# A two-layer encoder trunk: attention steps placed half a weight block later among the projections

## The edit

In the order of the steps, for each attention group g, `turn(g)` and `scores(g+1)` stand between the halves of a block and no longer ahead of it, and `scale(g+1)` and `apply(g)` stand behind the block and no longer between its halves. The eight filler products before the first `turn` of a layer are gone. The first 1 MB chunk of weights comes in two transfers with a semaphore each, and the split of the first piece waits for the first one only.

```diff
@@ -182,14 +182,17 @@
     else:
         last = (do("quart0", "wo1") + do("quart1", "wo1") + do("token0", "rms2") + do("quart2", "wo1") + do("quart3", "wo1")
                 + do("ahead", "w1") + do("evac", "wo1"))
+    def over(n, g, *after):
+
+        return (do("half0", n) + nxt(g) + [x for kind, key in after for x in do(kind, key)] + do("half1", n) + do("evac", n)
+                + apply(g))
+
     return (first + blk("bkv") + do("half0", "bq") + do("sums", "bks") + do("roots", "bks") + do("half1", "bq")
-            + do("spread", "bks") + do("evac", "bq") + do("norm", "bks") + blk("cq", *do("sums", "bqs"), *do("roots", "bqs"), *attend(0),
-                                                                       *do("scale", 0))
-            + do("warm", 8) + nxt(0) + blk("ck", *do("sums", "cqs"), *do("roots", "cqs"), *apply(0))
-            + nxt(1) + blk("cv", *do("sums", "cks"), *do("roots", "cks"), *apply(1))
-            + do("spread", "cks") + do("norm", "cks") + nxt(2) + blk("gB0", *apply(2)) + nxt(3) + blk("gB1", *apply(3))
-            + nxt(4) + blk("B0", *apply(4)) + blk("B1") + nxt(5) + blk("gC0", *apply(5))
-            + nxt(6) + blk("gC1", *apply(6)) + nxt(7) + blk("gA0", *apply(7)) + blk("C0")
+            + do("spread", "bks") + do("evac", "bq") + do("norm", "bks")
+            + blk("cq", *do("sums", "bqs"), *do("roots", "bqs"), *attend(0), *do("scale", 0))
+            + over("ck", 0, ("sums", "cqs"), ("roots", "cqs")) + over("cv", 1, ("sums", "cks"), ("roots", "cks"))
+            + do("spread", "cks") + do("norm", "cks") + over("gB0", 2) + over("gB1", 3) + over("B0", 4) + blk("B1")
+            + over("gC0", 5) + over("gC1", 6) + over("gA0", 7) + blk("C0")
             + do("lnmean", "lnmean") + blk("C1") + do("sums", "ln") + do("roots", "ln")
             + blk("gA1", *do("spread", "ln"), *do("norm", "ln")) + blk("A0") + blk("A1") + blk("wo0") + last)
 
@@ -334,6 +337,7 @@
 
 
         raw_loaded = [sem(f"raw_loaded{i}") for i in range(NRAW)]
+        first_loaded = sem("first_loaded")
         hi_ready, lo_ready, piece_used = sem("hi_ready"), sem("lo_ready"), sem("piece_used")
         par_loaded, con_loaded, tab_loaded = sem("par_loaded"), sem("con_loaded"), sem("tab_loaded")
         x_loaded = [sem(f"x_loaded{i}") for i in range(2)]
@@ -459,8 +463,13 @@
                 l = key[0] if src not in ("ffn_w1", "ffn_w3", "ffn_w2") else 0
                 rows = CHUNK // ncol
                 for k in range(k0, k0 + nk, rows):
-                    load_chunk(c, slot_view(c, rows), weight_view(src, l, k, rows, c0, ncol),
-                               2 * (c - NRAW) + 2 if c >= NRAW else None)
+                    if c == 0:
+                        sp.dma_start(slot_view(0, rows)[:, 0:rows // 2], weight_view(src, l, k, rows // 2, c0, ncol)).then_inc(first_loaded, 16)
+                        sp.dma_start(slot_view(0, rows)[:, rows // 2:rows],
+                                     weight_view(src, l, k + rows // 2, rows // 2, c0, ncol)).then_inc(raw_loaded[0], 16)
+                    else:
+                        load_chunk(c, slot_view(c, rows), weight_view(src, l, k, rows, c0, ncol),
+                                   2 * (c - NRAW) + 2 if c >= NRAW else None)
                     c += 1
                     if c == 1:
                         load_x(1)
@@ -612,7 +621,9 @@
 
             def split_hi(p, slot, chunk, chunk_turn, used):
 
-                if p % 2 == 0:
+                if p == 0:
+                    sc.wait_ge(first_loaded, 16)
+                elif p % 2 == 0 or p == 1:
                     sc.wait_ge(raw_loaded[chunk % NRAW], 16 * chunk_turn + 16)
                 if used is not None:
                     sc.wait_ge(piece_used, used)
```

## The program it belongs to

```python
for layer in range(2):                      # x: 256 tokens x 1024, float32
    h = rmsnorm(x, attn_norm_g[layer])
    z = h @ w_in[layer]                     # columns: conv GLU | window q,k,v | neighbourhood q,k,v | 3 gates
    y_a = conv_mixer(...)                   # GLU, depthwise conv of width 31, LayerNorm, swish, projection
    y_b = window_attention(...) @ wb_w_out  # 8 heads, QK norm, relative bias, one sink logit a head
    y_c = neighbourhood_attention(...) @ na_w_out   # 8 heads, QK norm, 2-D relative bias
    x = x + (sig(g_A)*y_A + sig(g_B)*y_B + sig(g_C)*y_C) @ w_o[layer]
    hf = rmsnorm(x, ffn_norm_g[layer])
    # layer 0: dense SwiGLU of width 2816; layer 1: top 2 of 8 SwiGLU experts of width 3584
    x = x + (swiglu(hf) if layer == 0 else moe_swiglu(hf))
```

## Where the time went without the edit

| | before |
|---|---|
| median of 3 runs | 1679.88 (1677.42 to 1680.11) |
| profiled execution | 1680.16, its span 1678.2, mean granted clock 0.996 |
| TensorE busy (PE) | 1662.0, 99% of the span |
| VectorE, ScalarE busy | 1417.1 (84%), 1204.3 (72%) |
| chain of waits that ended last | PE 95%, DVE 3%, DMA 1%, ACT 1% |
| TensorE idle in 0 to 712 (both mixers, dense FFN) | 2.9 at the start, 0.9 before L1538, 0.8 before L1624, 0.6 elsewhere |
| matmuls of 256 columns in the chain | 0.12 each, so 2.9 for a piece of 24 |
| `apply` of one group on TensorE (L1616) | 1.09 |
| `scores` of one group on TensorE (L1585) | 1.14 |
| copying the block cv out on ScalarE (L721, L722) | 0.60 and 0.59 |
| sigmoid of a gate block on ScalarE (L731) | 1.57, behind a table load of 1.28 |

### Profiler output for the unedited kernel

How to read it: one execution, slowest core, us unless ns; L and a number is a source line. 1 busy time by engine, 2 the same in 40 slices (tenths; PEclk the granted TensorE clock), 3 DMA queues, 4 the chain that set the end, 5 groups by cost and what they waited for, 6 DMA issues and landing times.

```text
span 1678.2 us, 27840 instructions
## 1 busy us (share of the span) xinstructions
PE 1662.0 (99%) x10056; PEld 1473.2 (88%) x10056; DVE 1417.1 (84%) x1670; ACT 1204.3 (72%) x1505; POOL 78.3 (5%) x105
## 2 busy tenths in 40 slices
PE   9999999999999999999999999999999999999997
PEld 9989999999999999988888888888888888888886
DVE  7898876556678896789999999899999999899898
ACT  5587665434557875478888888888888888888785
POOL 0231000000002100040000000000000000000100
PEclk9999999999999999999999999999999999999999
DMA  8659554564645444499999999999999999999994
GB/s 295 199 181 384 161 175 165 188 196 162 195 153 152 137 156 163 151 349 394 373 382 393 354 398 387 358 406 380 353 410 372 361 404 372 377 397 362 392 404 173
DMA packets 163420, 493.63 MB, mean 294 GB/s; under 512 B 8608, under 2 KB 13008, under 8 KB 163344
## 3 DMA queue, kind: packets, MB, share of 16 engines
q1 hardware_dynamic: 156656, 471.28, 76.3%
q0 software_dynamic: 6576, 21.23, 4.0%
q10 hardware_dynamic: 112, 0.08, 0.0%
HBM read 475.23 MB, written 17.32 MB: 293 GB/s over the span
## 4 chain that ended last, share of the span: by engine, by line
PE 95%; DVE 3%; DMA 1%; ACT 1%; issue 1%; DVEq 0%; ACTq 0%; SPq 0%
PE bank L1443 30%; PE bank L1445 29%; PE bank L1444 29%; PE bank L1751 1%; PE bank L1585 1%; PE bank L1616 1%; DMA raw<-in_moe_w 1%; PE bank L1601 1%; PE bank L1554 1%; PE bank L1698 1%; DVE wlo L933 1%; PE bank L1571 0%; PE bank L1739 0%; DVE gates L1363 0%; PE bank L1538 0%
## 5 line engine op out<-in xcount | busy, mean ns | idle before, releaser
L933 DVE TENSOR_TENSOR wlo<-raw,whi 128x1024 fp32r<-128x1024 f32 x878 | 1045.5, 1221 | 199.1 <-ACT whi L620 111.8
L780 ACT ACTIVATE whi<-raw 128x1024 fp32r<-128x1024 f32 x672 | 705.9, 1062 | 156.4 <-PE bank L1445 145.0
L1443 PE MATMUL bank<-whi,act 128*128 128x512 f32 x1344 | 527.2, 392 | 1.4 <-DVE wlo L933 0.8
L1445 PE MATMUL bank<-whi,act 128*128 128x512 f32 x1344 | 523.6, 390 | 0.0
L1444 PE MATMUL bank<-wlo,act 128*128 128x512 f32 x1344 | 523.0, 389 | 0.0
L1443 PEld LDWEIGHTS bank<-whi,act 128*128 128x128 f32 x1344 | 252.3, 188 | 53.4 <-DVE wlo L933 1.9
L1445 PEld LDWEIGHTS bank<-whi,act 128*128 128x128 f32 x1344 | 252.2, 188 | 53.2
L1444 PEld LDWEIGHTS bank<-wlo,act 128*128 128x128 f32 x1344 | 252.4, 188 | 51.4
L620 ACT ACTIVATE whi<-raw 128x1024 fp32r<-128x1024 f32 x206 | 213.1, 1055 | 94.7 <-PE bank L1445 92.7
L1443 PE MATMUL bank<-hhi,whi 128*128 128x256 f32 x896 | 258.8, 289 | 0.0
L1444 PE MATMUL bank<-hlo,whi 128*128 128x256 f32 x896 | 254.5, 284 | 0.0
(11 more groups left out here) (214 smaller groups left out, 1088.2 us busy)
## 6 DMA issues: line engine op xcount, KB each, us to landing
raw<-in_moe_w SPq DMA_DIRECT2D x336, 1024.0 KB, 8.0
raw<-in_w_in SPq DMA_DIRECT2D x50, 1024.0 KB, 5.3
raw<-in_ffn_w SPq DMA_DIRECT2D x33, 1024.0 KB, 5.1
slot_rows<-zero POOLq DMA_DIRECT2D x9, 1024.0 KB, 18.1
raw<-in_w_o SPq DMA_DIRECT2D x8, 1024.0 KB, 5.1
raw<-in_wb_w_out SPq DMA_DIRECT2D x4, 1024.0 KB, 5.2
raw<-in_na_w_out SPq DMA_DIRECT2D x4, 1024.0 KB, 5.5
raw<-in_conv_w_out SPq DMA_DIRECT2D x4, 1024.0 KB, 5.0
```

The costliest lines, as they stand in the source:

```text
L780: sc.activation(whi[:, s * PIECE:(s + 1) * PIECE], raw[:, r:r + PIECE], ACT.Copy).then_inc(hi_ready, 1)
L933: dv.tensor_tensor(wlo[:, w], raw[:, r:r + PIECE], whi[:, w].bitcast(F32), ALU.subtract).then_inc(lo_ready, 1)
L1443: pe.matmul(out, ahi, bhi, start=first, stop=False, skip_group_check=True)
L1445: return pe.matmul(out, alo, bhi, start=False, stop=last, skip_group_check=True)
```

## A guess before measuring

TensorE was taken to bound the mixers, busy without a gap. Terms: -3.9 + 3.4 + 1.6 + 1.4 = +2.5 us; with waits taken as partly covered, no change beyond 0.2%: 1681 us, range 1675.5 to 1687.

## On the chip

New time over old: 1.0137, so slower.

| | before | changed |
|---|---|---|
| median | 1679.99 (4 runs, 1677.42 to 1681.76) | 1703.04 (4 runs, 1697.62 to 1708.34) |
| ratio to before, 95% interval | | 1.0137 (1.0124 to 1.015) |
| profiled execution, its span | 1680.16, 1678.2 | 1708.34, 1706.4 |
| mean granted clock, profiled | 0.996 | 0.986 |
| TensorE idle (span less busy) | 16.2 | 33.3 |

The kernel is 23 us slower in the median. The profiled execution of the changed kernel was the slowest of its four runs. The four ran 1697.62, 1701.63, 1704.44 and 1708.34 us at mean granted clocks of 0.993, 0.991, 0.990 and 0.986; the more clock was granted, the shorter the run.

The account below looks back on a forecast made before the run.

Parts of the forecast that it names:

- The spread: Spread of key norms right behind the apply: TensorE waits for its second bank, some 1.7 us a layer, 3.4 in two.
- The sums: Sums of squares right behind the scores: wait until the first head's scores are read, 0.4 us, four times, 1.6.
- way to slower: VectorE behind with convolution taps: each sum waits 1.5 us, group 4's turn 2 us; adds 7 us, about 1689 us.
- The turn of group 4: Only one piece stands after the apply, sigmoid and scaling come later: estimated wait 0.7 us a layer, 1.4 in all.
- Such waits are often partly covered: Discount on the added waits: from a sum of +2.5 us to a forecast of no change beyond 0.2%.
- The fillers: Fillers before each layer's first transposes removed, half a block of real products covering that time: 1.95 us a layer, 3.9 saved.
- The split first chunk: TensorE starts up to 1 us sooner but waits at the fold for what it won; counted as nothing.

Follow-up runs that it names:

- the last kernel of the experiments: Changed kernel with sums before transposes, key-norm spread and group 4's steps moved, and ScalarE scaling and reading the apply before the block's copy or sigmoid: 1683.78 us.

## Afterwards

### Why the prediction was wrong

The main cause: with the attention steps between the blocks' halves and right behind the blocks, TensorE now comes to banks and to probabilities that VectorE and ScalarE haven't finished with. It waits 15.9 us in nine places where it did not wait before, and with five of them comes a granted clock of one half, by which 13.6 us more are lost than before in the profiled execution (some 10 us in the average run). Together 29.5 us, less 3.9 us of fillers, that is the 25.6 us by which the end of the mixers is later in the trace. With the steps put back in their old order and all else of the change kept, the kernel took 1682.05 us, beside 1703.04 with the change.

- **Where the waits would arise** was right. The prediction named three places: the sums of squares behind the scores, the turn (the transposes of the probabilities) of group 4, and the second half of the spread, the product that lays the key norms out over the rows. Of the new waits 15.3 of the 15.9 us are there.
- **The spread**, forecast 1.7 us a layer, measured 1.4. It was worked out link by link, with ScalarE's copy, scaling and reading of the apply and VectorE's subtraction in a chain that starts at the block's end, and held, since ScalarE was free there.
- **The sums**, forecast 0.4 us each and 1.6 in all, measured 1.8, 1.1, 3.2 and 1.1, which is 7.2. The step that failed took VectorE to be free when the scores arrive. It was at the split pieces and convolution taps of the half block before, which stand ahead of the scores in its own list: one piece and two taps where TensorE waited 1.8, two pieces and four taps where it waited 3.2. The prediction told this as its way to slower, at 1.5 us each; that is what came. Its time for that case, about 1689 us, lay above its own range.
- **The turn of group 4**, forecast 0.7 us a layer, measured 2.66. The prediction had the sigmoid and the scaling in the chain and put 0.7 on it as an estimate. The chain from table load to scaling (4.5 us) begun at the block's end would have cost about 0.3, since TensorE has 4.15 us of work there. What was left out is that ScalarE comes to it 2.3 us after the block's end, behind the last exponential of its softmax and a piece to split.
- **The granted clock** was left out of the sum. This is the largest miss in the profiled execution, 13.6 of 25.6 us; in the average run it is some 10 us, as large as the 9.5 us by which the waits were forecast too short (6.4 for 15.9). The kernel before has two stretches at half clock, behind a run of narrow products (sums and scores) and without any idle. The new waits stand near such products; whether these matter was not tested. With products of constants put into the waits, the real order unchanged, the kernel took 1697.1 us, 5.9 less, and lost 5.1 us to the clock from 12 to 680 where the changed kernel lost 17.0. The Trainium skill ("TensorE: Matmul & The Clock Gate", section "A second HAM failure mode: psum-queue depth-cycling") tells of a kernel in which short idles between groups of matmuls made the clock swing between half and full. This trace agrees in part: with five of the nine waits, of 1.1 to 3.2 us, the granted clock goes to 0.50 and back. But it also did so with no idle at all, in the kernel before from 66.0 to 69.4.
- **"Such waits are often partly covered"** took 1.5 us off the sum. Nothing was there to cover them, since TensorE was the busy engine. The runs even show the reverse: with the sums put ahead of the transposes, which took away their four waits, the spread's wait grew from 2.8 to 6.7 us. Waits were hiding one another.
- **The fillers** were worth 3.9 us as forecast, as long as half a block stands in their place. With the old order of steps kept and the fillers out (the first chunk still in two transfers), TensorE waited 2.3 us in each layer and the kernel was 0.13% slower than before.
- **The split first chunk** won nothing, as forecast, but for another reason, so that this part was right by luck. The prediction let TensorE start up to 1 us sooner and lose it at the fold, where it waits for VectorE to add up the squares of the first norm. It did not start sooner (12.12 against 12.03), because its own opening products end there.

So it was a forecast of no change beyond 0.2%, with a range up to 1687 us, and the kernel became 1.4% slower. The places were found; the two largest misses came from engines assumed free and a clock assumed full.

### What to carry to other kernels

When a step is moved on an engine that is always busy, list for each operand and each bank it takes who frees it, and what stands ahead of that in the other engine's own program order; an engine that is 84% busy isn't free at the moment you need it. Price each new wait twice, once for its length and once for the half clock that may come with it, and look at the granted clock in small windows, since a halved TensorE still counts as busy. Removing one wait in a chain of engines shows the next one: compare total idle and not the line that vanished.

### What the runs showed of the hardware

- Half clock came with five of nine idles of TensorE, of 1.1 to 3.2 us; in the longest it began 1.3 us before the wait ended, in the others behind it. All five had narrow products near them (2 columns in the sums, 64 rows in the scores), which does not show that these are the reason: behind the waits of 1.4 us in the spread it stayed full, and of the two waits of 2.7 us before the turn of group 4 one was followed by half clock and one was not, with the same products around both. In the kernel before it came once in each layer behind such products with no idle at all (0.50 from 66 to 69).
- Up to 70 us all the changed kernels have the same steps. The stretch at half clock from 66 was there in the profiled executions of the change itself and of the last kernel of the experiments, and not in those of the five others.
- With the waits filled by products of 128 columns, one stretch from 84.5 to 91.4 was still at half clock, behind 1.4 us of idle in two parts. It began 1.0 us into the two-column products, which took 2.68 us where 16 of them take 1.84 at full clock.
- The same program lost quite different amounts: its four runs had mean granted clocks from 0.986 to 0.993 and differed by 10.7 us. The kernel before, almost without idle, spread over 4.3 us in four runs.
